# Second-block attention by pairs of heads, and the last slab's products bank by bank

**Profiler page.** The page is one execution under the profiler, slowest core; times in us unless marked ns, Lnnn a source line. Parts: engine busy times, 40 slices in busy tenths (PEclk is TensorE's granted clock), DMA queues, the critical chain, the costliest instruction groups (busy, mean ns, idle before and its releaser), DMA issues.

```text
span 813.2 us, 13489 instructions
## 1 busy us (share of the span) xinstructions
PE 801.6 (99%) x5274; PEld 733.5 (90%) x5274; DVE 600.7 (74%) x777; ACT 457.4 (56%) x615; POOL 85.8 (11%) x94
## 2 busy tenths in 40 slices
PE   8999999999999999999999999999999999999996
PEld 8998889999999899999999899789999888888885
DVE  5994898676567897778878777777787856666663
ACT  6669856665335644454444766677546554454443
POOL 2330231000022000000000450500013000000000
PEclk9999999999999999999999999999999999999999
DMA  8754555444545454554544542433445555555521
GB/s 298 252 183 156 185 200 208 156 140 140 187 156 207 158 207 161 200 206 161 200 160 176 214 162 104 150 110 108 153 149 191 208 181 185 198 189 178 201 103 52
DMA packets 22588, 140.97 MB, mean 173 GB/s; under 512 B 3474, under 2 KB 3730, under 8 KB 6546
## 3 DMA queue, kind: packets, MB, share of 16 engines
q1 hardware_dynamic: 22258, 140.03, 47.8%
q10 hardware_dynamic: 288, 0.36, 0.2%
HBM read 139.33 MB, written 1.05 MB: 173 GB/s over the span
## 4 chain that ended last, share of the span: by engine, by line
PE 93%; DVE 2%; ACT 2%; DMA 1%; issue 1%; SPq 0%; DVEq 0%; ACTq 0%
PE pp L1414 20%; PE pp L1377 19%; PE pp L1378 19%; PE pp L1379 19%; PE pp L1416 10%; PE pp L1521 1%; PE pp L1497 1%; DMA raw<-in_slabs 1%; PE pp L1484 1%; PE pp L1507 1%; DVE wlo L848 1%; PE pp L1496 1%; PE pp L1523 1%; ACT whi L466 0%; ACT vv L827 0%
## 5 line engine op out<-in xcount | busy, mean ns | idle before, releaser
L848 DVE TENSOR_TENSOR wlo<-raw,whi 128x2048 fp32r<-128x2048 f32 x129 | 298.8, 2317 | 118.9 <-ACT whi L466 118.7
L466 ACT ACTIVATE whi<-raw 128x2048 fp32r<-128x2048 f32 x129 | 246.1, 1909 | 87.0 <-PE pp L1379 86.4
L1377 PE MATMUL pp<-ahi,whi 128*128 128x256 f32 x768 | 220.5, 287 | 2.2 <-DVE alo L863 0.8
L1414 PE MATMUL pp<-ahilo,whi 128*128 128x512 f32 x704 | 221.4, 396 | 0.0
L1379 PE MATMUL pp<-ahi,wlo 128*128 128x256 f32 x768 | 217.2, 283 | 0.0
L1378 PE MATMUL pp<-alo,whi 128*128 128x256 f32 x768 | 217.2, 283 | 0.0
L1416 PEld LDWEIGHTS pp<-ahilo,wlo 128*128 128x128 f32 x704 | 132.2, 188 | 31.1
L1377 PEld LDWEIGHTS pp<-ahi,whi 128*128 128x128 f32 x768 | 147.1, 192 | 3.9 <-issue 2.3
L1378 PEld LDWEIGHTS pp<-alo,whi 128*128 128x128 f32 x768 | 147.3, 192 | 0.1
L1379 PEld LDWEIGHTS pp<-ahi,wlo 128*128 128x128 f32 x768 | 147.2, 192 | 0.0
L1416 PE MATMUL pp<-ahilo,wlo 128*128 128x256 f32 x704 | 138.3, 278 | 0.0
(11 more groups left out here) (206 smaller groups left out, 869.9 us busy)
## 6 DMA issues: line engine op xcount, KB each, us to landing
raw<-in_slabs SPq DMA_DIRECT2D x125, 1024.0 KB, 4.8
raw<-in_slabs SPq DMA_DIRECT2D x4, 512.0 KB, 9.2
raw<-in_slabs SPq DMA_DIRECT2D x2, 832.0 KB, 5.0
raw<-in_slabs SPq DMA_DIRECT2D x2, 576.0 KB, 4.5
raw<-in_slabs SPq DMA_DIRECT2D x4, 256.0 KB, 6.0
out<-gg SPq DMA_DIRECT2D x4, 256.0 KB, 2.0
x_res<-in_xT SPq DMA_DIRECT2D x3, 256.0 KB, 6.3
gate<-in_final_norm_g SPq DMA_DIRECT2D x1, 512.0 KB, 5.9
```

Source lines behind the costliest of these rows:

```text
L466: e.activation(whi[slot][:, :], raw[slot][:, :], ACT.Copy).then_inc(hi_ready, 1)
L848: e.tensor_tensor(wlo[slot][:, :], raw[slot][:, :], whi[slot][:, :].bitcast(f32), ALU.subtract).then_inc(lo_ready, 1)
L1377: e.matmul(out, lhs[0], rhs[0], start=first, stop=False, skip_group_check=True)
L1414: e.matmul(out[:, m, :], w[m][0], ACT2[:, k, :], start=k == 0, stop=False, skip_group_check=True)
```

**Timings so far.**

- time, median of three: 815.15 us (814.81 to 815.32)
- the profiled execution: 815.03 us, span 813.2 us
- granted TensorE clock, mean: 0.999
- PE busy: 801.6 us, 99% of the span
- DVE, ACT busy: 600.7 us (74%), 457.4 us (56%)
- PE share of the chain that ended last: 93%
- 500 to 529 us: PE busy: 27.86 of 29.00 us
- 529 to 560 us: PE busy: 30.27 of 31.00 us
- 795 to 813.2 us: PE busy: 11.51 of 18.20 us

**Reference program.**

```python
def second_block(...):
    h = rmsnorm_2(x, mix_norm_g)
    proj = h @ w_in                    # qa, ka, va, q_lat, kv_lat, k_r, g_a, g_b
    # sliding window: 8 query heads of 64 share 2 key/value heads, with a sink
    o_a = swa_sink_attention(rope(qa), rope(ka), va, sinks)
    # latent attention: 8 heads, 96 wide for scores, 64 wide for values
    qb = rmsnorm_2(q_lat, q_norm_g) @ w_uq
    kvb = rmsnorm_2(kv_lat, kv_norm_g) @ w_ukv
    o_b = mla_attention(qb[nope, rope], kvb[nope], rope(k_r), kvb[v])
    y = sigmoid(g_a) * (o_a @ w_o_swa) + sigmoid(g_b) * (o_b @ w_o_mla)
    x = x + y @ w_out
    h = rmsnorm_2(x, ffn_norm_g)
    x = x + (silu(h @ w_gate) * (h @ w_up)) @ w_down
    return rmsnorm_2(x, final_norm_g)
```

**Change tried.** Units of one head become eight pairs of heads (four of sliding-window heads, four of latent ones). The scores of a sliding-window pair lie on the two 64-row halves of the array, the values of each pair on its two 64-column halves, into one bank. Each elementwise step handles both heads in one instruction, except the exponentials, which stay one for each head and half. Tables place the steps of pair p in slabs counted from `S2_GA`, at two places of a slab: at its start (transposes and values), and in its middle (scores and transposes of the probabilities). On VectorE normalization and maxima of a slab stand ahead of that slab's `pre(s + 2)`; the late cuts of `S2_UQ` to `S2_UKV` stay at the end of their slabs. In the last slab the products go bank by bank, each bank is squared when it is done, the root's table is loaded ahead of them, and ScalarE scales one of the last two output banks. The first block's attention only loses its second-block branches, which the cut of the diff leaves out, as it does semaphores and the renamed evacuations.

```diff
-    if S_GATE <= s < S_PR + LAG_PV:
-        return [s - S_GATE]
-    if S2_GA <= s <= S2_OMLA:
-        first = sum(STEPS_AT[:s - S2_GA])
-        return [100 + first + i for i in range(STEPS_AT[s - S2_GA])]
-    return []
-STEPS_AT = [0, 2, 2, 1, 1, 1, 1, 2, 2, 2, 2, 2, 2, 1]
+    return [s - S_GATE] if S_GATE <= s < S_PR + LAG_PV else []
+PAIR_TURN = {1: 0, 2: 1, 3: 2, 8: 4, 9: 5, 10: 6, 11: 7}
+PAIR_TURN_LATE = {4: 3}
+PAIR_S = {1: 0, 2: 1, 3: 2, 5: 3, 8: 4, 9: 5, 10: 6, 11: 7}
+PAIR_PT = {2: 0, 3: 1, 5: 2, 7: 3, 9: 4, 10: 5, 11: 6, 12: 7}
+PAIR_PV = {3: 0, 4: 1, 6: 2, 8: 3, 10: 4, 11: 5, 12: 6, 13: 7}
...
+def pairs_at(s):
+    return tuple(table.get(s - S2_GA) for table in (PAIR_TURN, PAIR_TURN_LATE, PAIR_S, PAIR_PT, PAIR_PV))
...
+        PST2, PSS2 = pp[1], pp[3]
+        PSPT2 = pp[2][:, :, :].rearrange("p b n -> p (b n)")
+        PSPV2 = ps[5][:, SEQ:2 * SEQ]
+        PSCQ = (ps[3], ps[4], ps[3])
+        soft = (sm, pr)
...
+            def pair_turned(p):
+                e.wait_ge(aT, pair(p))
+                e.wait_ge(aS, pair(p) - 1)
+                if p < 4:
+                    ins = e.activation(qkT[:, 0, :, :], PST[:, :].rearrange("p (i n) -> p i n", i=2), ACT.Copy)
+                else:
+                    ins = e.activation(qkT[0:MLA_D, :, :, :].rearrange("p u i n -> p u (i n)"), PST2[0:MLA_D, :, :],
+                                       ACT.Copy)
+                ins.then_inc(aTe, 1)
+            def pair_probs(p):
+                e.wait_ge(aPT, pair(p))
+                e.wait_ge(aPV, pair(p) - 1)
+                e.activation(pT[:, :, :].rearrange("p u n -> p (u n)"), PSPT2[:, 0:6 * P], ACT.Copy).then_inc(aPTe, 1)
+            def pair_hi(p):
+                e.wait_ge(aPV, pair(p))
+                e.activation(pairs[2][0][:, p, :], PSPV2, ACT.Copy).then_inc(aH, 1)
+            def pair_exp(p):
+                e.wait_ge(aM, pair(p))
+                x = soft[p % 2]
+                for i in range(2):
+                    for h, cols in ((0, slice(0, P)), (1, slice(P, 3 * P))):
+                        ins = e.activation(x[:, i, cols], x[:, i, cols], ACT.Exp, bias=nb2[:, i, h:h + 1],
+                                           scale=(64 if p < 4 else MLA_D) ** -0.5,
+                                           accum_out=sums2[:, i, h:h + 1])
+                if p < 4:
+                    ins = e.activation(esink2[:, :, :], zs2[:, :, :], ACT.Exp)
+                ins.then_inc(aE, 1)
...
             for s in range(S2_GA, FFN2):
-                steps = steps_at(s)
-                for step in steps[:1]:
-                    att(step)
+                turn, late_turn, scores, probs, values = pairs_at(s)
+                if turn is not None:
+                    pair_turned(turn)
+                if values is not None:
+                    pair_hi(values)
                 if early_att(s) and not late_cut(s):
                     pre(s + 2)
-                for step in steps[1:]:
-                    att(step)
+                if S2_UQ <= s < S2_UKV:
+                    uq_evac(s, 0)
+                if s == S2_UKV:
+                    kv_evac(1)
+                if late_turn is not None:
+                    pair_turned(late_turn)
+                if probs is not None:
+                    pair_probs(probs)
                 if s == S2_GA + 1:
                     cq_parts(0)
                     cq_parts(1)
                 if s == S2_GA + 2:
                     cq_parts(2)
                 if S2_UQ <= s < S2_UKV:
-                    for h in range(HALVES):
-                        g = GROUP_OF[(s, h)]
-                        e.wait_ge(group_done, g + 1)
-                        i = s - S2_UQ
-                        free_bank(e.activation(qbf[:, h, QLAT * i:QLAT * i + QLAT], ps[BANK[g]][:, 0:QLAT], ACT.Copy))
+                    uq_evac(s, 1)
                 if s == S2_UKV:
-                    for i in (1, 3):
-                        g = GROUP_OF[(s, i)]
-                        e.wait_ge(group_done, g + 1)
-                        for dst, src in kv_parts(ps[BANK[g]], i // 2, 1):
-                            ins = e.activation(dst, src, ACT.Copy)
-                        free_bank(ins)
-                if S2_UQ <= s <= S2_UKV:
+                    kv_evac(3)
+                if late_cut(s):
                     pre(s + 2)
+                if scores is not None:
+                    pair_exp(scores)
...
+            def square_sum(h, c):
+                e.wait_ge(down_bank, 4 + 2 * h + c + 1)
+                e.activation(VV[:, 0:512], ps[2 + 2 * h + c][:, :], ACT.Square,
+                             accum_out=fin[:, 2 * h + c:2 * h + c + 1]).then_inc(fin_sq, 1)
+                e.wait_ge(fin_sq, 2 * h + c + 1)
+            e.activation(root2[:, 0:1], epst[:, :], ACT.Sqrt)
             for h in range(HALVES):
-                e.wait_ge(down_bank, 4 + h + 1)
-                for c in range(2):
-                    ins = e.activation(VV[:, 0:512], ps[2 + 2 * h + c][:, :], ACT.Square,
-                                       accum_out=fin[:, 2 * h + c:2 * h + c + 1])
-                    link(ins)
-                link(e.activation(fin2[:, h:h + 1], fin[:, 2 * h:2 * h + 1], ACT.Identity,
-                                  bias=fin[:, 2 * h + 1:2 * h + 2]))
-                e.activation(fin2[:, 2 + h:3 + h], fin2[:, h:h + 1], ACT.Sqrt, bias=epst[:, :],
+                square_sum(h, 0)
+                e.activation(fin2[:, h:h + 1], fin[:, 2 * h:2 * h + 1], ACT.Identity, bias=epst[:, :],
+                             scale=1.0 / D).then_inc(fin_part, 1)
+                square_sum(h, 1)
+                e.wait_ge(fin_part, h + 1)
+                e.activation(fin2[:, 2 + h:3 + h], fin[:, 2 * h + 1:2 * h + 2], ACT.Sqrt, bias=fin2[:, h:h + 1],
                              scale=1.0 / D).then_inc(fin_root, 1)
+            e.wait_ge(fin_r, 2)
+            e.wait_ge(y_gained, 1)
+            e.activation(outp[:, 1, 0:512], outp[:, 1, 0:512], ACT.Copy, scale=finr[:, 1:2]).then_inc(y_scaled, 1)
+            e.wait_ge(y_scaled, 1)
+            e.dma_start(t["out"][0][P:2 * P, 0:512], outp[:, 1, 0:512]).then_inc(out_done, 16)
...
+            def pair_norm(p):
+                e.wait_ge(aE, pair(p))
+                x = soft[p % 2]
+                if p < 4:
+                    link(e.tensor_tensor(sums2[:, :, :], sums2[:, :, :], esink2[:, :, :], ALU.add))
+                link(e.reciprocal(rinv2[:, :, :], sums2[:, :, :]))
+                for h, cols in ((0, slice(0, P)), (1, slice(P, 3 * P))):
+                    r = rinv2[:, :, h:h + 1].to_broadcast([P, 2, P * (h + 1)])
+                    ins = e.tensor_tensor(x[:, 0:2, cols], x[:, 0:2, cols], r, ALU.mult)
+                ins.then_inc(aN, 1)
+            def pair_max(p):
+                e.wait_ge(aS, pair(p))
+                e.wait_ge(aPT, pair(p) - 2)
+                x = soft[p % 2][:, 0:2, :]
+                mask = masks[:, 1 if p < 4 else 0, :].unsqueeze(1).to_broadcast([P, 2, 3 * P])
+                link(e.tensor_tensor(x, PSS2[:, :, 0:3 * P], mask, ALU.add))
+                e.reduce_max(mx2[:, :, 0], x[:, :, 0:P], AX)
+                link(e.reduce_max(mx2[:, :, 1], x[:, :, P:3 * P], AX))
+                if p < 4:
+                    sink, minus = (sinks[:, i, :].rearrange("p (i c) -> p i c", i=2)[:, :, p:p + 1].to_broadcast(
+                        [P, 2, 2]) for i in range(2))
+                    link(e.scalar_tensor_tensor(nb2[:, :, :], mx2[:, :, :], -(64 ** -0.5), minus, ALU.mult, ALU.min))
+                    e.tensor_tensor(zs2[:, :, :], nb2[:, :, :], sink, ALU.add).then_inc(aM, 1)
+                else:
+                    e.tensor_scalar(nb2[:, :, :], mx2[:, :, :], -(MLA_D ** -0.5), None, ALU.mult).then_inc(aM, 1)
+            def pair_lo(p):
+                e.wait_ge(aH, pair(p))
+                e.tensor_tensor(pairs[2][1][:, p, :], PSPV2, pairs[2][0][:, p, :].bitcast(f32),
+                                ALU.subtract).then_inc(aL, 1)
...
-                steps = steps_at(s)
+                _, _, scores, probs, values = pairs_at(s)
                 if s == S2_UKV:
                     kv_evac(0)
-                for step in steps[:1]:
-                    att(step)
-                if early_att(s) and not late_cut(s) and s < S2_OUT - 1:
-                    pre(s + 2)
-                for step in steps[1:]:
-                    att(step)
+                if values is not None:
+                    pair_lo(values)
+                if probs is not None:
+                    pair_norm(probs)
                 if S2_OSWA <= s < S2_OMLA:
                     e.wait_ge(gate_t, 12)
                     c = 4 * (s - S2_OSWA)
                     branch(GROUP_OF[(s, 0)], slice(c, c + 2), T0)
+                if scores is not None:
+                    pair_max(scores)
+                if early_att(s) and not late_cut(s) and s < S2_OUT - 1:
+                    pre(s + 2)
...
```

(269 more changed lines are left out.)

12 lines of the change are left out of this document (removed).

**Estimate beforehand.** TensorE was taken to bound the kernel around the change (27.86 of 29.00 us busy from 500 to 529 us). The terms, 815.15 - 5.5 - 1.9 - 2.1 + 8.9, gave 814.6 us; it predicted 814.4 us, from 809.5 to 818.5 us.

**After the run.** About level: a run takes 0.35% more time than it did.

The changed kernel takes 818.1 us (816.37 to 819.01) beside 815.32 us for the kernel before, a ratio of 1.0035 with a 95% interval of 1.0026 to 1.0043: slower by 0.35%.

What follows compares the result with a forecast made beforehand.

Steps and rivals of the forecast that it cites:

- the price of these waits: TensorE's waits behind the late cuts of S2_UQ and S2_UKV: 8.9 us added in all, with no term for the clock.
- TensorE's own work: Attention pairs: with overlapping halves, scores fall from 1.70 to 1.0 us, values from 1.14 to 0.8 us; 5.5 us less.
- New waits: Normalization behind the S2_UQ and S2_UKV cuts, and S2_UKV's third group: 3.6, 3.3 and 2.0 us, 8.9 us more.
- Old waits: TensorE's earlier waits at scores and values, 1.14 + 0.73 us, go: 1.9 us less.
- The end: After TensorE's last record: about 2.5 us of work stays of 4.6 us up to the output products' end, 2.1 us less.
- The strongest way to a slower kernel: Array halves do not overlap at all: 5.5 us come back, 820 us; chance of a slower kernel 0.25.

**Why the prediction was wrong.**

The main cause of the slower kernel is the place of two normalizations in VectorE's queue. The prediction named the waits that follow from it, but priced them short. With pairs of heads, the normalization of pairs 2 and 3 and the transposes that need it fall into one slab, and in VectorE's order the normalization stands behind the lo part that is made only after the slab before has left its banks. TensorE waited for it 4.15 and 3.35 us. With those two normalizations put ahead of the lo parts, and nothing else changed, the kernel took 806.5 us instead of 818.1 us, less than the 815.1 us of the kernel before.

The step that failed is the price of these waits. The prediction summed all waits to 8.9 us and put the clock behind them at nothing, as if TensorE ran at full speed again once a wait was over. Its terms sum to 814.6 us, and it forecast 814.4 us, with no term for the 0.2 us between them: hardly a change. But after both long waits TensorE worked at the lower level of its clock: 3.7 us at 0.54 and 5.3 us at 0.50. From the first transpose after the wait to the values (first wait), and to the next transposes of queries and keys (second), the changed kernel took 3.96 and 5.97 us; with the waits filled by products of ones, whose results are overwritten, it took 2.37 and 3.59 us. The difference, 1.6 + 2.4 = 4.0 us, is what was left out, and with the waits filled the whole kernel took 814.3 us, 3.8 us less. The Trainium skill's page "TensorE: Matmul & The Clock Gate", section "HAM oscillation — how this bites in real kernels", prices such time at the lower level as that time times (1 - 1.2/2.4). For 3.7 + 5.3 us that is an estimate of 4.5 us, and the traces' 4.0 us agrees roughly.

The other terms, one by one:

- **TensorE's own work: 5.5 us less forecast, about 7.0 us measured.** It was assumed that the two halves of the array work at the same time, while the two passes of each float32 product follow each other, and the starts of the records show just that. Scores of a sliding-window pair fell from 1.70 to 0.86 us (four pairs, 3.4 us), values from 1.14 to 0.80 us (eight pairs, 2.7 us), and the probability transposes, which the forecast left out, from 0.78 to 0.64 us in a sliding-window pair and from 0.66 to 0.57 us in a latent one (0.9 us). The Trainium skill's page "TensorEngine Tiling (Array Packing)", section "Theoretical Speedup", gives up to 2x for a dimension of 64 or less. The row halves reached 2.0x here, the column halves 1.4x. On the column halves, too, the two heads' records start 0.007 us apart, but behind the last of them the next product starts 0.20 us later (502.985 to 503.188 us), where it started 0.03 us later behind one head's values on the whole array; what takes that time was not tested.
- **New waits: 8.9 us forecast; 4.15 + 0.15 + 3.35 + 1.77 = 9.4 us measured.** The three long ones stand where they were forecast, as 3.6, 3.3 and 2.0 us; 0.15 us for an earlier pair came on top. The first was sized too short because normalizing a pair took 1.8 us there (520.12 to 521.93 us) and not 1.2 us; the forecast's own figures for the chain from the last product of the slab before to the normalized probabilities, 519.1 - 514.2 + 1.2, give 6.1 us and not its 6.2 us.
- **Old waits: 1.9 us less, as forecast.** The two waits for a lo part of the values (1.2 us in all) and the smaller ones in these slabs are no longer in the list of waits.
- **The end: 2.1 us less forecast, 1.5 us by the traces, 1.45 us with the end changed alone.** The last products of the output end 2.2 us closer to TensorE's last record, as forecast. The forecast left out that the last two stores are now issued together, and the time behind the products grew from 2.45 to 3.2 us.

Together: 815.3 - 7.0 - 1.9 - 1.5 + 9.4 + 4.0 = 818.3 us, beside 818.1 us measured. It is luck that the forecast missed by no more: TensorE's own work fell 1.5 us further than forecast and hid that much of what the clock cost. The strongest way to a slower kernel that the prediction named, halves that do not overlap, did not happen.

**What to carry to other kernels.**

When a change takes work away from the engine that sets the pace, look at which waits that work had covered: each consumer's chain through the in-order queues has to be walked again, and an operation whose inputs are long ready must not stand behind one that waits for a late event. A wait of TensorE costs itself and the slower clock that can follow it, here 4.0 us on top of 7.5 us. When such a wait can't be moved away, throw-away products in it can bring the clock's part back: here the kernel took 3.8 us less.

**What the runs showed of the hardware that was not expected.**

After TensorE had been idle for 4.15 and for 3.35 us, it worked at 0.54 and 0.50 of full clock for the next 3.7 and 5.3 us; after a wait of 1.77 us it worked at 1.00. The second time the clock had already fallen within the wait, over which it averages 0.79. With products of ones in these two waits, 3.84 and 3.07 us long, the clock stayed at 1.00, although the products' results were thrown away.
